# Job matmuls inside attention: row halves beside the value products, or 128-row matmuls behind them

## The diff under test

Inside attention, the plan works on two slots at a time. Up to four jobs are taken for two slots. In the first slot each job's bottom 64 rows run beside the top 64 rows of a value product; in the second the job's top 64 rows run beside the value product's bottom 64 rows. In A four jobs are taken when a credit that grows by 2.75 for two slots has reached 4; in B up to four each time. At slot 2 of each chunk jobs (up to 8 in B) still run as 128-row matmuls; slots 4 and 5 hold value products alone, and the work behind attention stays with 128-row matmuls. The short items (L and others) run ahead of the rows of their slot instead of behind the jobs. Each slot's rows wait for the rows before them (`p_h`, `p_pv`). Banks are held for 3 slots after GT, not 4; a chunk's queries are loaded 24 slots ahead of it, not 88; the plan has 100 more slots. The body of `short_items` is the code removed below its call, unchanged, so it is cut here.

```diff
@@ -368,7 +368,7 @@
 CHUNKS = [(kind, j, qc) for kind, qc in QUARTERS for j in range(4)]
 NCH = len(CHUNKS)
 NSTEP = 64 * NCH
-NSLOT = NSTEP + 240
+NSLOT = NSTEP + 340
 FULL = NSTEP + 2
 RP = 9
 ACH = [c for c in range(NCH) if CHUNKS[c][0] == "A"]
@@ -377,7 +377,7 @@
 KORD = [14, 15] + OWN[1:] + [t for t in range(14) if t not in OWN[1:]]
 QAT = {KORD.index(t): i for i, t in enumerate(OWN) if i}
-HOLD = {"QA": 4, "QB": 4, "QT": 4, "G": 2, "KX": 2, "KY": 2, "VB": 2, "L": 2, "L2": 4, "MS": 4, "YA": 2, "YB": 2, "WO": 2, "NF": 4, "GT": 4, "UP": 2, "DN": 2, "NL": 4}
+HOLD = {"QA": 4, "QB": 4, "QT": 4, "G": 2, "KX": 2, "KY": 2, "VB": 2, "L": 2, "L2": 4, "MS": 4, "YA": 2, "YB": 2, "WO": 2, "NF": 4, "GT": 3, "UP": 2, "DN": 2, "NL": 4}
 def is_b(n):
...
@@ -500,7 +501,35 @@
     return 0
-def make_plan(rate_kv=1.4, rate_g=2.8, rate_f=2.7):
+def value_units(m, n0):
+    return [("V", n0, m), ("V", n0 + 1, m)]
+def pair_rows(plan, s, units):
+    r, c = s % 64, s // 64
+    if s == 0 or r == 2:
+        if c < NCH and r == 2:
+            plan.rows[s + 1] = list(zip(value_units(0, s - 2), value_units(1, s - 2)))
+        return
+    if r == 4:
+        plan.rows[s] = list(zip(value_units(1, s - 4) + value_units(1, s - 2), value_units(0, s - 4) + value_units(0, s - 2)))
+        plan.rows[s + 1] = list(zip(value_units(0, s - 2), value_units(1, s - 2)))
+        return
+    n0 = s - 2
+    if units:
+        values = value_units(0, n0) + value_units(1, n0)
+        jobs = [("J", it, k) for it, k in units] + [None] * (4 - len(units))
+        plan.rows[s] = list(zip(values, jobs))
+        plan.rows[s + 1] = list(zip(jobs, values))
+    else:
+        plan.rows[s] = list(zip(value_units(0, n0), value_units(1, n0)))
+        plan.rows[s + 1] = list(zip(value_units(1, n0), value_units(0, n0)))
+def make_plan(rate_a=2.75):
     plan = Plan()
     queue = kvb_items()
+    def take(n, s, e, full):
+        out = []
+        while len(out) < n:
+            if not cur and queue:
+                it = queue[0]
+                first = earliest(plan, it, s)
+                free = free_banks(s)
+                if first is None or first > s or not free:
+                    break
+                if it.kind in ("NF", "NL"):
+                    if out:
+                        break
+                    queue.pop(0)
+                    place_single(it, free[0], s, full)
+                    break
+                b = free[0]
+                it.bank, it.first = b, s
+                it.prev = getprev(plan, b)
+                plan.lastof[b] = it
+                plan.at[(it.kind, it.key)] = it
+                it.done = 0
+                holder[b] = it
+                queue.pop(0)
+                cur.append(it)
+            if not cur:
+                break
+            it = cur[0]
+            out.append((it, it.done))
+            it.done += 1
+            if it.done == it.nmm:
+                plan.finish_item(it, e)
+                banks[it.bank] = e + hold(it.kind, full)
+                holder[it.bank] = None
+                cur.remove(it)
+        return out
     for s in range(NSLOT):
         if s == FULL:
@@ -534,70 +613,30 @@
                 specials.append(Item("QT", key, 1, s))
         if not full and s % 2:
             continue
-        first = (cur + queue)[0].kind if cur or queue else None
-        rate = rate_g if first == "G" else rate_f if first and first not in ("QA", "QB", "KX", "KY", "VB") else rate_kv
-        credit = min(credit + 2 * rate + {2: 4, 4: -4}.get(s % 64, 0), 9.0) if not full else 8.0
+        if not queue and later and not cur and s > (max(1280, (plan.at[("G", (3, 15))].last or s) + 8) if len(later) < 5 else 1024):
...
-            plan.jobs[s].append((pick, pick.done))
-            pick.done += 1
-            credit -= 1
-            if pick.done == pick.nmm:
-                plan.finish_item(pick, s)
-                banks[pick.bank] = s + hold(pick.kind, full)
-                holder[pick.bank] = None
-                cur.remove(pick)
+        if full:
+            plan.whole[s] = take(8, s, s, True)
+            continue
+        in_b = s < NSTEP and CHUNKS[s // 64][0] == "B"
+        credit = min(credit + rate_a, 8.0)
+        room = 8 if in_b else 4 if credit >= 4 else 0
+        if s % 64 == 2:
+            plan.whole[s] = take(room, s, s, False)
+            credit -= len(plan.whole[s])
+            pair_rows(plan, s, [])
+        elif s % 64 == 4 or s < 4:
+            pair_rows(plan, s, [])
+        else:
+            units = take(min(room, 4), s, s + 1, False)
+            credit -= len(units)
+            pair_rows(plan, s, units)
     plan.left = (cur, queue, later, specials)
     return plan
@@ -703,7 +742,7 @@
         s = W0 + p if p < 4 else pv_slot(BSTEPS[8 * (p - 4) + 7]) + 2
         sp[max(s, W0)].append(("PC", p))
     for c in range(3, NCH):
-        sp[64 * (c - 1) - 24].append(("Q", c))
+        sp[64 * c - 24].append(("Q", c))
     for qc in range(4):
         sp[W1 + 20 if qc == 0 else done("G", (3, 15)) + 8 if qc == 1 else done("NL", (qc - 2,)) + 18].append(("XR", qc))
         for o in range(8):
...
+def whole_jobs(g, f, p, s):
+    for i, (it, k) in enumerate(PLAN.whole[s]):
+        job_waits(g, f, p, it, k)
+        lhsT, rhs = job_operands(g, f, it, k, slice(0, 128))
+        ins = p.e.matmul(bank_ap(g, it.bank), lhsT=lhsT, rhs=rhs, start=(k == 0), stop=(k == it.nmm - 1))
+        if k == it.nmm - 1:
+            ins.then_inc(done_sem(f, it.kind), 1)
+        elif i == len(PLAN.whole[s]) - 1 and s < FULL:
+            ins.then_inc(f.p_h, 1)
+            f.n_h += 1
+def job_half(g, f, p, it, k, half):
+    job_waits(g, f, p, it, k)
+    lhsT, rhs = job_operands(g, f, it, k, slice(64 * half, 64 * half + 64))
+    return p.e.matmul(bank_ap(g, it.bank), lhsT=lhsT, rhs=rhs, start=(k == 0 and half == 1), stop=(k == it.nmm - 1 and half == 0))
+def value_half(g, f, p, n, m, half):
+    k = (n // 64, m)
+    f.halves[k] = f.halves.get(k, 0) + 1
+    return values_half(g, f, p, n, m, half, f.halves[k] == 1, f.halves[k] == 128)
+def values_done(f, n):
+    return n % 2 == 1 and f.halves[n // 64, 0] == f.halves.get((n // 64, 1)) == 2 * (n % 64 + 1)
 def att_tensor(g, f, p, s0, s1):
     if s0 == 0:
         after_front(g, p)
@@ -913,61 +1020,43 @@
         if s + 2 < NSTEP:
             scores_half(g, f, p, s + 2, 0)
             scores_half(g, f, p, s + 2, 1).then_inc(f.p_s, 1)
-        steps = PLAN.pv[s - s % 2]
-        order = s // 2 % 2 ^ s % 2
-        if s % 2:
-            p.wait_ge(f.p_h, sum(1 for x in range(0, s, 2) if PLAN.pv[x]))
-        for i, n in enumerate(steps):
-            for half in range(2):
-                m = order ^ half
-                k = (n // 64, m)
-                f.halves[k] = f.halves.get(k, 0) + 1
-                ins = values_half(g, f, p, n, m, half, f.halves[k] == 1, f.halves[k] == 128)
-                if half == 1 and i == len(steps) - 1:
-                    if s % 2:
-                        ins.then_inc(f.p_pv, len(steps))
-                    else:
-                        ins.then_inc(f.p_h, 1)
-        for it, m in PLAN.jobs[s]:
-            job_waits(g, f, p, it, m)
-            lhsT, rhs = job_operands(g, f, it, m, slice(0, 128))
-            ins = p.e.matmul(bank_ap(g, it.bank), lhsT=lhsT, rhs=rhs, start=(m == 0), stop=(m == it.nmm - 1))
-            if m == it.nmm - 1:
-                ins.then_inc(done_sem(f, it.kind), 1)
-        for it in PLAN.single[s]:
-            wait_bank(f, p, it)
-            out = bank_ap(g, it.bank)
-            if it.kind == "L":
-                c, q = it.key
-                n0 = 64 * c + 4 * q
-                p.wait_ge(f.a_p, n0 + 4)
-                for i in range(4):
-                    ins = p.e.matmul(out[32 * i:32 * i + 32, :], lhsT=g.ones_b[:, 0:32], rhs=f.P[(n0 + i) % RP][:, 512:1024], start=True, stop=True)
-                ins.then_inc(f.p_l, 1)
-            elif it.kind == "QT":
-                p.wait_ge(f.v_qp, it.n)
-                for u in range(8):
-                    ins = p.e.transpose(out.bitcast(BF16)[:, u * 128:(u + 1) * 128], g.qpost[:, u * 128:(u + 1) * 128], g.ident[:])
-                ins.then_inc(f.p_qt, 1)
-            elif it.kind == "L2":
-                p.wait_ge(f.v_acc, 64 * it.n)
-                p.wait_ge(f.v_l, 16 * it.n)
-                for i in range(4):
-                    p.e.matmul(out[:, i:i + 1], lhsT=f.acc1[it.n % 2][:, i * 128:(i + 1) * 128], rhs=g.ones_f[:, 0:1], start=True, stop=True)
-                    ins = p.e.matmul(out[:, 4 + i:5 + i], lhsT=f.acc2[it.n % 2][:, i * 128:(i + 1) * 128], rhs=g.r32_f[:, 0:1], start=True, stop=True)
-                ins.then_inc(f.p_l2, 1)
-            elif it.kind == "MS":
-                p.wait_ge(f.v_dd, it.n)
-                for i in range(4):
-                    ins = p.e.matmul(out[:, i:i + 1], lhsT=f.o2[:, i * 128:(i + 1) * 128], rhs=g.ones_f[:, 0:1], start=True, stop=True)
```

(117 more changed lines are left out.)

## What the kernel has to compute

```python
h = rms_norm(x, norm_mix)
aq, ak, av, bq, bk, bv, ga, gb = split_cols(h @ w_in)   # 512,128,128,512,512,512,1024,1024
oa = softmax(rope(norm(aq)) @ rope(norm(ak)).T / 8) @ av          # A: 8 heads of 64, 2 kv heads
p  = softmax(rope(bq) @ rope(bk).T / 8)                           # B: 4 heads x 2 maps of 64
ob = rms_norm((p[0] - lam * p[1]) @ bv, subln_b) * (1 - lambda_init)
y  = sigmoid(ga) * (oa @ w_proj_a) + sigmoid(gb) * (ob @ w_proj_b)
x  = x + y @ w_out
h  = rms_norm(x, norm_ffn)
x  = x + (silu(h @ w_gate_ffn) * (h @ w_up_ffn)) @ w_down_ffn     # d_ff 2816
out = rms_norm(x, norm_final)
```

## Where the time went without the edit

| What | Value |
|---|---|
| time, median of 3 runs | 3290.06 us (3274.59 to 3293.66) |
| span of the profiled execution (slowest core, core 1) | 3250.7 us |
| spans of the eight cores | 3227.2 to 3250.7 us |
| PE busy | 2917.1 us, 90% |
| ACT busy | 2253.4 us, 69% |
| DVE busy | 1776.1 us, 55% |
| exp on ACT (line 985), 2048 times | 1979.8 us busy, 1028 ns each; 494.9 us idle ahead of them |
| value products of B (line 902), 4096 halves | 622.6 us busy |
| value products of A (line 903), 4096 halves | 618.7 us busy |
| sums of P on DVE (line 1048) | 694.9 us busy, 689 ns each |
| chain that ended last, by engine | PE 72%, DVE 9%, issue 7%, ACT 6%, DMA 4% |

### One profiled run, no edit

How to read it: one execution, slowest core, us unless ns; L and a number is a source line. 1 busy time by engine, 2 the same in 40 slices (tenths; PEclk the granted TensorE clock), 3 DMA queues, 4 the chain that set the end, 5 groups by cost and what they waited for, 6 DMA issues and landing times.

```text
span 3250.7 us, 61653 instructions; the slowest of 8 cores (3227.2 to 3250.7 us)
## 1 busy us (share of the span) xinstructions
PE 2917.1 (90%) x19402; PEld 1147.0 (35%) x19402; DVE 1776.1 (55%) x2713; ACT 2253.4 (69%) x2602; POOL 391.2 (12%) x371
## 2 busy tenths in 40 slices
PE   4889888999999999889999889998889997899887
PEld 3672323333333333333333333333333332333333
DVE  5883334332222221046668877777877768775533
ACT  2568887888899999997778666676757765663111
POOL 3351110112322310000000000000000000000000
PEclk8769999999999999999999999999989999999988
DMA  6654232324434333043334433334533335233533
GB/s 185 192 190 122 64 102 69 98 68 109 116 93 124 87 81 75 3 140 94 98 93 131 119 80 110 101 113 132 146 90 110 109 113 170 79 101 101 172 108 123
DMA packets 162329, 358.36 MB, mean 110 GB/s; under 512 B 21728, under 2 KB 56864, under 8 KB 152736
## 3 DMA queue, kind: packets, MB, share of 16 engines
q1 hardware_dynamic: 152880, 308.66, 30.8%
q0 software_dynamic: 9136, 45.74, 7.7%
HBM read 343.16 MB, written 68.30 MB: 127 GB/s over the span
## 4 chain that ended last, share of the span: by engine, by line
PE 72%; DVE 9%; issue 7%; ACT 6%; DMA 4%; DVEq 0%; POOL 0%; ACTq 0%; SPq 0%; POOLq 0%
PE ps L936 29%; PE ps L903 12%; PE ps L902 9%; PE ps L887 8%; PE ps L886 6%; ACT P L985 5%; PE ps L947 2%; DVE acc L1048 2%; PE ps L188 1%; DMA xf<-x_T 1%; PE ps L195 1%; DMA rrn<-r_scr 1%; DVE acc L1165 1%; DMA r_scr<-rp 1%; PE ps L964 0%
## 5 line engine op out<-in xcount | busy, mean ns | idle before, releaser
L985 ACT ACTIVATE P<-ps 128x1024 bf16<-128x1024 f32 x2048 | 1979.8, 1028 | 494.9 <-PE ps L886 331.3
L1048 DVE TENSOR_TENSOR acc<-acc,P 128x512 f32<-128x512 f32 x1008 | 694.9, 689 | 213.5 <-ACT P L985 184.9
L902 PE MATMUL ps<-P,vb 64*128 64x512 bf16 x4096 | 622.6, 385 | 6.3 <-DVE o L1061 6.3
L903 PE MATMUL ps<-P,VA 64*128 64x512 bf16 x4096 | 618.7, 381 | 0.0
L887 PE MATMUL ps<-qc,KA 64*128 64x512 bf16 x2048 | 401.9, 386 | 67.4 <-ACT P L985 51.4
L936 PE MATMUL ps<-yT,W 128*128 128x512 bf16 x1664 | 413.9, 390 | 50.6 <-DVE acc L1165 21.9
L886 PE MATMUL ps<-qc,kb 64*128 64x512 bf16 x2048 | 401.7, 389 | 28.6 <-ACT P L985 22.4
L902 PEld LDWEIGHTS ps<-P,vb 64*128 64x128 bf16 x4096 | 207.8, 96 | 177.4 <-issue 25.1
L903 PEld LDWEIGHTS ps<-P,VA 64*128 64x128 bf16 x4096 | 209.5, 95 | 152.1 <-issue 15.3
L936 PEld LDWEIGHTS ps<-yT,W 128*128 128x128 bf16 x1664 | 147.8, 99 | 304.7 <-issue 169.2
L887 PEld LDWEIGHTS ps<-qc,KA 64*128 64x128 bf16 x2048 | 113.8, 93 | 396.8 <-issue 358.5
(11 more groups left out here) (176 smaller groups left out, 2354.2 us busy)
## 6 DMA issues: line engine op xcount, KB each, us to landing
W<-w_scr SPq DMA_DIRECT2D x352, 256.0 KB, 2.9
kb<-k_scr SPq DMA_DIRECT2D x128, 256.0 KB, 3.2
vb<-v_scr SPq DMA_DIRECT2D x128, 256.0 KB, 3.9
kxf<-x_T SPq DMA_DIRECT2D x14, 2048.0 KB, 11.6
w_scr<-w_all POOLq DMA_DIRECT2D x100, 256.0 KB, 4.4
xf<-x_T SPq DMA_DIRECT2D x16, 1024.0 KB, 10.0
oaT<-x_T SPq DMA_DIRECT2D x16, 1024.0 KB, 10.6
ktb<-tab_b SPq DMA_DIRECT2D x16, 512.0 KB, 4.1
```

Source lines behind the costliest of these rows:

```text
L902: return p.e.matmul(out, lhsT=f.vb[i % 4][r, (kt % 8) * 128:(kt % 8 + 1) * 128], rhs=rhs, start=start, stop=stop)
L903: return p.e.matmul(out, lhsT=g.VA[r, kt, 64 * m:64 * m + 128], rhs=rhs, start=start, stop=stop)
L985: a.e.activation(out=f.P[n % RP][:], in_=g.PS[n % 2][:], func=AF.Exp, scale=0.125).then_inc(f.a_p, 1)
L1048: v.e.tensor_tensor(out=acc[:], in0=acc[:], in1=P[:, 0:512], op=ALU.add).then_inc(f.v_acc, 1)
```

## Measured

Run time went up by 2.7%.

The kernel became slower: 3367.45 us (3340.56 to 3385.05, 4 runs) against 3282.32 us (4 runs of the kernel before on the same chip), a ratio of 1.027 with a 95% interval of 1.021 to 1.034. I had forecast 3120 us.

What follows compares the result with a forecast made beforehand. PE was taken to set the pace, ACT close behind. B saving about 230 us, A 30 to 50 us, and 70 to 110 us coming back gave about -170 us: 3120 us, 8 in 10 between 3020 and 3230 us.

Steps and rivals of the forecast that it cites:

- The switches: PE in B: changes between half-row and full-row matmuls cost 0.10 us going in, 0.11 us out, 0.21 us per two slots, all removed.
- The present wait shows no gap: PE between scores (2203.11) and values (2203.33): one score pair already hides the wait for the rows before, without a gap.
- the strongest way to the other side: Rows waiting in each slot: 0.1 us stall for 2048 slots plus longer tail, about 3330 us; slower by over 1%: 0.09.
- B at 2.63 us for two slots: Attention's second stretch: two slots fall from 3.08 us to 2.63 us, saving about 512 x 0.45 = 230 us.
- DVE's floor of 2.37 us: DVE in B: its work for two slots, 231 of 300 us at 3.08 us, is 2.37 us and allows no less.
- Smaller portions halve PE's idle time behind DVE: PE waiting for DVE to drain a bank: a burst stood 0.72 us; smaller portions of jobs should halve the idle.
- 250 to 400 jobs behind attention for 70 to 110 us: Work behind attention: 250 to 400 jobs move there, at 1098 matmuls per 300 us, giving back 70 to 110 us.
- A 30 to 50 us shorter towards ACT's floor: Attention's first stretch, ACT 90% busy: it can fall towards the time ACT needs, by 30 to 50 us.

## Afterwards

### Why the prediction was wrong

**Main cause of the measured 2.7%.** In the changed kernel each slot's rows wait until the rows of the slot before have ended, because top and bottom halves add up in the same PSUM banks, and one score pair is too short to hide that end. The rows start 0.31 us behind the scores instead of 0.21 us. A variant put the value products on the top rows and the jobs on the bottom rows in all slots that hold jobs; it leaves out the other half of both, has the same number of matmuls, and most of these waits are gone. It took 0.978 of the time before instead of 1.027. So the waits cost about 4.8% by the times (3.6% by the span of core 0): without them the same plan gains 2.2%, with them it loses 2.7%.

The second cause is the plan that pairing brings. With the jobs of the changed plan issued in the old way, as 128-row matmuls behind the value products, the kernel took 1.025 of the time before, and the changed kernel takes 1.027. So the plan costs 2.5%, and the pairing earned nothing to set against it: what it saved, the waits took. Its portions, four jobs for two slots or none, cost about as much by themselves: in the otherwise unchanged kernel with about as many jobs behind attention, that rule took the ratio from 0.998 to 1.021. The opposite test, the changed plan in the old way with finer portions, gave 1.016 after 1.025, which is within noise.

**The switches: right in size.** I said a change between half-row and full-row matmuls costs 0.10 us going in and 0.11 us coming out, 0.21 us for two slots, and that pairing takes it away. It did: in the variant without the waits a slot with jobs takes 1.08 us, five pairs at 0.215 us and nothing more. And the whole changed plan took 1.025 with these switches and no new waits, and 0.978 with neither.

**"The present wait shows no gap": the step that failed.** I took scores at 2203.11 us and values at 2203.33 us as proof that a wait behind one score pair is free. But those rows belong to an even slot, which had no wait: the kernel before turned its order round every second slot, so that an even slot goes on with the halves of the odd slot before it. Its one wait for two slots lies behind the jobs, or, in a group without jobs, behind an idle time that ACT sets. The changed kernel has two such waits for two slots, and neither is hidden: the rows start 0.10 us later each time, 0.20 us for two slots, against the 0.21 us saved. Counted from scores to scores, the waits made a slot with jobs 0.11 us longer in A (1.19 against 1.08 us) and 0.16 us in B (1.24 against 1.08 us). I had named a stall of 0.1 us a slot as the strongest way to the other side, with 3330 us, and should have given it far more than the 9% for slower.

**B at 2.63 us for two slots: missed.** Measured were 1448.0 / 512 = 2.83 us. The base was off too: I took 3.08 us from 900 us in the middle of B, while all of B took 1539.1 / 512 = 3.01 us. So B gave 91 us and not 230 us. None of these 91 us needs the pairing: the kernel before with 553 jobs moved out saved 128 us there, where the changed kernel moved 548. DVE's floor of 2.37 us was no floor either: its work went down with the jobs, 1073.39 / 512 = 2.10 us for two slots.

**Smaller portions halve PE's idle time behind DVE: missed.** From 1450 to 2850 us, PE of core 0 waited 93 us for DVE before and 99 us after.

**250 to 400 jobs behind attention for 70 to 110 us: too few and too cheap.** It was 548 jobs and 163 us on core 0, 0.297 us each, where I took 0.27 us. Before, 114 of B's 512 groups of two slots had no job, and the others took up to nine; now 124 have none, and almost all others stop at four. Yet this is not the reason for the loss: moving 553 jobs in the kernel before took 128 us from B and added 164 us behind it, and the ratio was 0.998.

**A 30 to 50 us shorter towards ACT's floor: missed.** It became 4.5 us longer. I took 1.02 us as ACT's time for a step, but that is the length of one exp, and exps follow each other every 0.92 us, so two slots can take 1.83 us. Where jobs stood, PE was the bound in A all along, with 2.15 us for two slots with three jobs, and without the waits A fell by 54 us.

The Trainium skill, TensorEngine Tiling (Array Packing), "Key Properties", says that changing the tiling mode drains TensorE. This case's trace agrees: in the kernel before, 0.31 us pass from the start of the last value half to the start of the first job (the median of 771 such places on core 1), where 0.215 us is the pace. The wait for one's own rows that took its place costs as much, 0.10 us.

What stays open: the variant without the waits takes away the wait and the passing of a sum between top and bottom rows together, so which of the two takes the time is not shown. Nor was an order tried in which an even slot goes on with the halves of the odd slot before it, as the kernel before does; by its code it would need one wait for two slots. And the parts of the changed plan other than its portions were not taken apart: banks counted as held into the second slot, full-row jobs at slot 2 of each chunk, queries loaded 24 slots ahead. With the portions alone B took 1387 us and the ratio was 1.021, with the whole plan issued in the old way 1434.5 us and 1.025, and the number of jobs behind attention differed by 32.

### What to carry to other kernels

Before you trade a mode switch for finer interleaving, list which accumulations now pass from one row group to the other, and what stands between the two: here each crossing cost at least as much as the switch it replaced, 0.10 us. A wait that shows no gap proves something only if it is really there and nothing longer hides it; look up in the program which slot has it. Work that comes in fixed portions wastes the slots that get none, since their time is set by another engine: here 208 instead of 116 of A's 512 groups were left empty, and A took 42 us more.

### What the runs showed of the hardware

A switch from 64-row to 128-row matmuls and a wait for one's own rows behind one 512-column pair cost alike, 0.10 us each: the next matmul starts 0.31 us behind the last one's start instead of 0.215 us at the switch, and 0.31 us behind the scores instead of 0.21 us at the wait. PE's timeline before, core 1, late in A, where no jobs run (start, us from start to end, line):

```profile
1299.74 0.39 PE L887 MATMUL ps<-qc,KA 64*128 64x512 bf16 x2
...
1300.65 0.39 PE L887 MATMUL ps<-qc,KA 64*128 64x512 bf16 x2
...
1301.57 0.39 PE L887 MATMUL ps<-qc,KA 64*128 64x512 bf16 x2
```

Each score pair there follows an exp, and they come 0.91 to 0.92 us apart, while the shortest of six exps in that stretch lasts 1.017 us: exps that follow each other overlap by about 0.10 us, so mean length times count overstates what ACT needs. The Trainium skill, ScalarE: Activation LUTs, "What ACT_TABLE_LOAD costs", gives 93 ns for the overlap of back-to-back ACTIVATEs; the trace agrees within 0.01 us.
